# Moving the VectorE copy of turned attention weights behind the scores and weights of its step

## The edit

In each step of `dve_units` the copy of pair s-3, where DVE makes it, is no longer the first thing of the step but follows the score of pair s and the weight of pair s-1. The order on the other engines, the waits and the work itself are the same.

```diff
@@ -1377,14 +1377,14 @@
     def dve_units(self, dve):
         k, n, q = self.k, len(self.pairs), 0
         for step in range(n + self.COPY_LAG):
+            if step < n:
+                self.dve_score(dve, step)
+            if 1 <= step < n + 1:
+                self.dve_weight(dve, step - 1)
             j = step - self.COPY_LAG
             if 0 <= j < n and self.copied_by_dve(j):
                 out, src = self.copy_in(dve, j)
                 dve.tensor_copy(out, src).then_inc(k.att_copied, 1)
-            if step < n:
-                self.dve_score(dve, step)
-            if 1 <= step < n + 1:
-                self.dve_weight(dve, step - 1)
             if q < 4 and step - self.VALUE_LAG - 1 >= self.quarter_end[q]:
                 self.dve_quarter(dve, q)
                 q += 1
```

## What the kernel has to compute

```python
def fox_mixer(h, w_in, b_f, q_norm_g, k_norm_g, w_out):
    ...
        s = jnp.einsum('bhqd,bhkd->bhqk', qi, k).astype(jnp.float32) * scale
        s = s + cqi[..., None] - c[:, :, None, :]
        ...
        s = jnp.where(key_pos[None, :] <= qpos[:, None], s, MASK_VALUE)
        p = jax.nn.softmax(s, axis=-1)
        return jnp.einsum('bhqk,bhkd->bhqd', p.astype(v.dtype), v)

def reference(...):
    x = first_block(x, ...)     # swiglu, hgrn2, swiglu; swiglu, fox_mixer, swiglu
    return second_block(x, ...) # nsa_mixer + memory attention, moe; mla_mixer + memory attention, moe
```

## Baseline

| what | before |
|---|---|
| time, median of 3 runs | 2225.71 us (2225.35 to 2233.53) |
| the profiled execution: its own time | 2233.53 us |
| its span in the trace | 2231.7 us |
| PE busy | 2108.8 us (94%) |
| DVE busy | 1483.2 us (66%) |
| ACT busy | 1157.1 us (52%) |
| the copies by DVE (L1383) | 7 in all, 946 to 1224 ns each |

### One profiled run, no edit

One profiled execution on the slowest core, in us unless ns is written; L12 is line 12 of the kernel. 1 busy time (PEld: TensorE's weight loads), 2 busy tenths in 40 slices (PEclk: granted clock), 3 DMA queues, 4 the chain that ended last, 5 costly groups with the idle time before them and its releaser, 6 DMA issues. The chain is left out here.

```text
span 2231.7 us, 36800 instructions
## 1 busy us (share of the span) xinstructions
PE 2108.8 (94%) x14195; PEld 1892.5 (85%) x14195; DVE 1483.2 (66%) x2248; ACT 1157.1 (52%) x1655; POOL 26.1 (1%) x34
## 2 busy tenths in 40 slices
PE   7999999999999999889999988999999989999997
PEld 6999897999999978779998977787778758778876
DVE  5665675665666644476564456789888466888896
ACT  4343533534444335464433336678776455777774
POOL 1000000000000020000000000000000000000000
PEclk9999999999999999999999979999999999999999
DMA  8555222654445523334454521599996514799991
GB/s 278 191 196 177 95 82 90 216 179 169 170 170 175 197 80 128 138 114 170 169 186 143 148 73 58 180 328 334 342 317 212 217 38 170 244 318 325 318 358 56
DMA packets 312310, 421.09 MB, mean 189 GB/s; under 512 B 7844, under 2 KB 266304, under 8 KB 312096
## 3 DMA queue, kind: packets, MB, share of 16 engines
q1 hardware_dynamic: 308864, 415.93, 54.5%
q10 hardware_dynamic: 2816, 2.38, 0.5%
q0 software_dynamic: 544, 1.62, 0.2%
HBM read 416.70 MB, written 1.05 MB: 187 GB/s over the span
## 5 line engine op out<-in xcount | busy, mean ns | idle before, releaser
L2816 DVE TENSOR_TENSOR w_lo<-weight_ring,w_hi 128x1024 fp32r<-128x1024 f32 x384 | 449.3, 1220 | 35.9 <-ACT w_hi L2665 31.2
L569 PE MATMUL banks<-x_hi,w_hi 128*128 128x256 f32 x1408 | 401.0, 285 | 8.5 <-DVE w_lo L522 7.7
L570 PE MATMUL banks<-x_lo,w_hi 128*128 128x256 f32 x1408 | 399.3, 284 | 0.0
L571 PE MATMUL banks<-x_hi,w_lo 128*128 128x256 f32 x1408 | 399.3, 284 | 0.0
L2665 ACT ACTIVATE w_hi<-weight_ring 128x1024 fp32r<-128x1024 f32 x384 | 382.3, 1053 | 21.4 <-PE banks L2552 21.3
L515 ACT ACTIVATE w_hi<-weight_ring 128x1024 fp32r<-128x1024 f32 x88 | 93.0, 1057 | 418.5 <-PE banks L571 418.3
L887 DVE TENSOR_TENSOR pieces<-weight_ring,pieces 128x512 fp32r<-128x512 f32 (+2 forms) x245 | 166.3, 689 | 193.8 <-ACT pieces L876 192.3
L876 ACT ACTIVATE pieces<-weight_ring 128x512 fp32r<-128x512 f32 (+2 forms) x245 | 150.9, 627 | 251.3 <-PE banks L823 244.5
L569 PEld LDWEIGHTS banks<-x_hi,w_hi 128*128 128x128 f32 x1408 | 271.2, 193 | 10.8 <-DVE w_lo L522 8.6
L570 PEld LDWEIGHTS banks<-x_lo,w_hi 128*128 128x128 f32 x1408 | 271.3, 193 | 0.1
L571 PEld LDWEIGHTS banks<-x_hi,w_lo 128*128 128x128 f32 x1408 | 271.2, 193 | 0.0
(11 more groups left out here) (367 smaller groups left out, 3907.3 us busy)
## 6 DMA issues: line engine op xcount, KB each, us to landing
weight_ring<-in_ffn_w_in SPq DMA_DIRECT2D x88, 1024.0 KB, 7.5
weight_ring<-in_moe_w_gate SPq DMA_DIRECT2D x64, 1024.0 KB, 6.6
weight_ring<-in_moe_w_up SPq DMA_DIRECT2D x64, 1024.0 KB, 9.2
weight_ring<-in_moe_w_down SPq DMA_DIRECT2D x64, 1024.0 KB, 11.1
weight_ring<-in_ffn_w_out SPq DMA_DIRECT2D x44, 1024.0 KB, 9.6
weight_ring<-in_hg_w_in SPq DMA_DIRECT2D x12, 1024.0 KB, 8.2
weight_ring<-in_fox_w_in SPq DMA_DIRECT2D x12, 1024.0 KB, 8.5
weight_ring<-in_nsa_w_in SPq DMA_DIRECT2D x10, 1024.0 KB, 7.8
```

The source lines that it names most:

```text
L569: pe.matmul(out, w_hi, m_hi, start=start, stop=False, skip_group_check=True)
L570: pe.matmul(out, w_hi, m_lo, start=False, stop=False, skip_group_check=True)
L571: return pe.matmul(out, w_lo, m_hi, start=False, stop=stop, skip_group_check=True)
L2816: dve.tensor_tensor(self.piece(s, p, self.w_lo), self.piece(s, p), self.piece(s, p, self.w_hi.bitcast(F32)), ALU.subtract).then_inc(sem[ki ...
```

## A guess before measuring

The attention stages were taken as bounded by a loop between PE and DVE, neither full. Terms of 2.8 + 6.0 + 1.5 + 3.0 = 13.3 us of added waits led to a forecast of 2239 us, range 2234 to 2245.

## Measured

New time over old: 1.0092, so slower.

The changed kernel took 2249.71 us (median of 5 runs, 2242.08 to 2252.71) against 2230.31 us for the kernel before in the same measurement (5 runs, 2225.35 to 2233.53). Over all 30 runs of the changed kernel on record (mean 2249.9 us, against a mean of 2229.4 for the five before) the ratio is 1.0092, with a 95% interval of 1.0080 to 1.0104: slower by 0.92%, or 20.5 us. The span of the profiled execution went from 2231.7 to 2250.5 us.

A forecast was written before the change was run, and what follows sets the result against it.

The forecast's parts named there:

- the loop between PE and DVE: Attention stages: neither engine is full, a loop between them bounds the stages, so a late copy is paid almost in full.
- the terms forecast for the waits: Five moved copies in the three attention stages: 2.8 + 6.0 + 1.5 + 3.0 = 13.3 us.
- forgetting attention 2.8 forecast: Fox, turn of pair 4: starts at 961.9 instead of 959.1, with pair 6's score starting about 0.4 us earlier; +2.8 us.
- sparse attention 6.0 for two copies and 1.5 for the third: NSA: two turns 3.7 us later, 3.0 counted for each; the third copy has only a weight ahead, about 1.5 us.
- latent attention 3.0: MLA: its one moved copy was put at 3.0 us, like NSA's.
- two of the seven copies would not move: Last step of their stage: no score or weight is left there, so these copies stay put and five move.
- nothing later would give the time back: After the late copies: nothing later gives the 13.3 us back.
- the clock: PE idle some 3 us more at each of NSA's copies may keep the clock low: a microsecond or two, by guess.
- The row read for the clock: Profile row around the first of NSA's copies: granted clock of 0.81.
- The strongest case for the other side: Attention loop: earlier scores, shrinking DVE waits and later steps catch up; some 5 us remain, 2230 us; "same" given 0.23.

## Afterwards

### Why the direction was right and the size was not

The main cause: the copy that frees the only PSUM place of the turned weights now stands behind a score and a weight on DVE, and PE, whose next turn needs that place, waits for it, with the value product and the next score queued behind the turn. PE's waits for the five moved copies rose to 3.51 us (forgetting attention), 3.70, 3.71 and 2.17 (sparse) and 3.77 (latent), 16.9 us together against 1.6 before, and the three attention stages grew by 21.5 us in the trace, for a time that is longer by 0.92%, 20.5 us. Of the 21.5 us, 13.9 are the waits passed on, and 7.6 are products that ran at a lower TensorE clock after the waits.

- That the loop between PE and DVE would pass the delay of a late copy on nearly in full: right. With PE's gaps filled by products of zeros, which leave the waits and take the clock's part away, the stages stood 13.9 us above the kernel before; the terms forecast for the waits gave 13.3.
- The terms one by one, by the same run: forgetting attention 2.8 forecast, 3.0 measured (31.44 - 28.47 us), as DVE could start its score only 0.2 us earlier and not 0.4; sparse attention 6.0 for two copies and 1.5 for the third, 7.6 measured (60.78 - 53.17); latent attention 3.0, 3.3 measured (34.11 - 30.78). That the sparse attention's sum fits so well is in part luck: by the starts of its value products the three copies cost about 2.8, 2.7 and 1.8 us, and some 0.4 us lay ahead of the first of them. That two of the seven copies would not move was right as well.
- That nothing later would give the time back: right as far as the traces tell. The rest of the program was 2.7 us shorter in the changed kernel's trace, and it differed by up to 7.6 us among the six traces taken of these kernels (2111.7 to 2119.3 us), with no work in it changed.
- The step that failed is the clock. The forecast put it at a microsecond or two by guess, and only in the skew of its range: the sum of 13.3 us holds nothing for it. It cost 7.6 us. Behind PE's long wait in mid-stage the granted clock fell from 1.00 to between 0.50 and 0.61 over 4 us, so to the lower of its two levels, 1.2 GHz instead of 2.4, for most of them, and this when DVE stood still and ACT nearly so (0.81 us of work in the 4 us), and both waited for PE's turn, value product and score. In the forgetting attention they took 1.33, 1.55 and 1.12 us (the score's first four products) where they had taken 0.85, 0.87 and 0.70. In the latent attention a fifth slow stretch came two steps later, after a wait of 2.07 us. With the gaps filled the clock was 1.00 behind the copies again, and the stages came down by those 7.6 us: 1.6 in the forgetting attention, 2.6 in the sparse and 3.4 in the latent. The times agree, though single runs overlap, with means of 2250.2 us for the change and 2242.9 for the filled kernel on the same chip, and ratios to before of 1.0092 (1.0077 to 1.0108) and 1.0065 (1.0046 to 1.0083).
- The Trainium skill, "TensorE: Matmul & The Clock Gate", section "The HAM clock gate (the "warmup" mystery)", says that "the default state is throttled, and activity releases the throttle". The traces agree: with the waiting PE kept active, the clock was 1.00 in the 4 us behind the same copies, where it had been 0.50 to 0.61.
- The row read for the clock was misread. In the kernel before, a granted clock of 0.81 over the 20 us around the first copy of the sparse attention seemed to say that the clock was low there already; cut in two, it was 0.54 in the first 8 us, at the start of the stage, and 1.00 from there through the copy. Nothing was low at the copies, so there was all the more to lose.
- The base of the forecast was low by luck of the draw: its 2239 us stand on a median of 2225.71 us of three runs, and five runs of the same kernel gave 2230.31. Of the 10.7 us by which the median of 2249.71 lies above the forecast, 4.6 come from there; the other 6.1 are what the change cost beyond the 13.3 forecast, by the medians.
- The strongest case for the other side was slack: DVE starts its score earlier and later steps catch up. It did not hold. DVE's earlier start ends at once in a standstill of 4.55 us for the next score in the forgetting attention, where it waited 0.70 us before. With the copy moved behind the score alone, ahead of the weight, the sparse attention, with the clock at 1.00 behind its two mid-stage copies, still took 3.2 us longer.

What stays open: how the times of one kernel come to spread over 8 to 10 us. With the copy between score and weight two runs took some 2239.7 us and two some 2249.2; the profile shows one of the shorter. The spread goes with the clock: the longer two had a mean granted clock of 0.975 and the shorter two 0.979, which over some 2240 us of nearly full PE is worth about 0.004 / 0.98 x 2240 = 9 us, an estimate from these figures. What makes the clock differ from run to run is not shown. So what the attention stages add is known from the traces of the two kernels (21.5 us, with 2.7 less elsewhere), while what the rest of the program does from run to run was not taken apart.

### What to carry to other kernels

When an instruction frees a buffer that another engine waits for, ask what that engine has queued behind the wait: here a copy of 0.95 us held PE's turn, value product and next score. In the forgetting attention it started 3.0 us later, and the stage took 3.0 us longer even at the full clock. Then price the gap twice: once as the wait, and once as the products behind it at the lower clock, if those products are what everyone waits for (here 13.9 and 7.6 us). A granted clock that is a mean over a window should be cut at the event in question before it is used.

### What was not expected of the hardware

In the changed kernel a PE gap of 3.5 to 3.8 us ahead of a turn was followed by the lower clock in all four places where it occurred, and the low stretch came behind the gap, when the products ran again. Shorter gaps went either way. With the copy moved behind the score alone, gaps of 2.36 and 2.62 us were followed by a clock of 0.66 and 0.60 over 4 us, and two of 2.35 us by 1.00. A gap of 1.92 us late in the forgetting attention was harmless in the changed kernel; one of 1.91 us at the same place, in a kernel with products of zeros in the gaps ahead of the late turns alone, was followed by a value product of 1.55 us instead of 0.87. Late in the latent attention it was the other way round: 2.07 us in the changed kernel were followed by a turn of 1.94 us instead of 1.06, and 2.26 us at the same place in that filled kernel by one of 1.06.
